# Two chained transformer blocks on one core: moving weight splits, norm tiles, states and heads between slots

### What is the reference?

```python
def second_block(x, mem, ...):
    h = rmsnorm(x, norm_mix)
    proj = h @ w_in                       # q k v z xbc dt gates
    attn = windowed_gqa_sink(q, k, v, attn_sink)     # 16 heads, 4 key heads
    ssd = ssd_branch(z, xbc, dt_raw, ...)
    merged = sigmoid(gate_a) * (attn @ w_attn_branch) + sigmoid(gate_b) * (ssd @ w_ssd_branch)
    x = x + merged @ w_out
    ...

def ssd_chunked(x, dt, A, Bm, Cm):        # forward, and again on the flipped sequence
    CB = einsum('bclgn,bcsgn->bcgls', Cc, Bc)
    Wd = CB[:, :, :, None] * segsum_exp(adt)                 # per head
    y_diag = einsum('bcgrls,bcsgrp->bclgrp', Wd, xdt)
    states = einsum('bcsgn,bcgrs,bcsgrp->bcgrpn', Bc, decay_states, xdt)
    # scan over 4 chunks of 128: prev = prev * chunk_decay + states
    y_off = einsum('bclgn,bcgrpn,bcgrl->bclgrp', Cc, prev, exp(a_cs))
```

### What does the change do?

Five lists of slots and one order change. The weight units of bc0 may be split two slots later (`more`). In bc0's normalization tile 1 is squared and scaled in slot -5 counted from bc0, tile 2 is scaled a slot later, which puts it behind the residual of the last tile in VectorE's loop, and the second turn of tile 1 is a slot later. In the first round the states start three slots later, then two, and the heads one; in the other rounds the first six states are one slot later. The second C-times-B product and the first two output turns are one slot later in all rounds. ScalarE does the rounding of finished attention tiles (A2S) ahead of the exponentials (A2_AT[1]) of the same slot.

```diff
--- before.py
+++ after.py
@@ -190,7 +190,9 @@
     first, free = zip(*[x for b in BLOCKS for x in uses(b)])
     at = []
     for j in range(N_UNITS):
-        s = -1 if j < 4 else max(free[j - NHL] + 1 if j >= NHL else 8, at[-1] + 1, first[j] - (8 if BLK["xq"].u0 <= j < BLK["xo"].u0 else 14))
+
+        more = 2 * (BLK["bc0"].u0 <= j < BLK["xs0"].u0)
+        s = -1 if j < 4 else max(free[j - NHL] + 1 + more if j >= NHL else 8, at[-1] + 1, first[j] - (8 if BLK["xq"].u0 <= j < BLK["xo"].u0 else 14))
         assert s < first[j], (j, s, first[j])
         at.append(s)
     return at, first
@@ -277,6 +279,11 @@
         base = s0(name) - 12 + 4 * t
         turn = base + 4 + late + (0, 0, 2, 2 - late)[t]
         N_S0.append(base + 1 + (t < 3)), N_S1.append(base + 2), N_HN.append(base + 3 + late), N_TR.extend([turn, turn + 1])
+
+
+N_S0[9] = N_S1[9] = N_HN[9] = s0("bc0") - 5
+N_HN[10] += 1
+N_TR[19] += 1
 for t in range(2):
     base = s0("wa0") + 3 + t
     N_S0.append(-1), N_S1.append(base), N_HN.append(base + 3), N_TR.extend([base + 6 + t, base + 7 + t])
@@ -324,21 +331,23 @@
 CV_AT, TH_AT, SL_AT = when(CV_T), when([s + 3 for s in CV_T]), when([s + 4 for s in CV_T])
 TN_T = [s + (7 if i % 8 < 2 else 6 if i % 8 < 6 else 8) for i, s in enumerate(CV_T)]
 TN_T[1] += 2
-TN_T[5] += 1
+TN_T[4] += 1
+TN_T[5] += 2
 TN_AT, TC_AT = when(TN_T), when([s + 1 for s in TN_T])
-CM_T = [x + s for x in X0 for s in (6, 26)]
+CM_T = [x + s for x in X0 for s in (6, 27)]
 CM_T[0] += 3
 CM_AT, CE_AT = when(CM_T), when([s + (1 if g % 2 == 0 else 2) for g, s in enumerate(CM_T)])
-HD_T = [x + 12 + 4 * r for x in X0 for r in range(8)]
+HD_T = [x + 12 + 4 * r + (x == X0[0]) for x in X0 for r in range(8)]
 HD_AT = [when([s + d for s in HD_T]) for d in (-6, 0, 1, 2, 3)]
 HD_AT += [when([s + d + (h % 8 == 7) for h, s in enumerate(HD_T)]) for d in (6, 7)]
-ST_T = [x + s for x in X0 for s in (15, 16, 20, 21, 25, 26, 36, 37, 40, 41, 45, 46)]
+ST_T = [x + s for x in X0 for s in (16, 17, 21, 22, 26, 27, 36, 37, 40, 41, 45, 46)]
+ST_T[:6] = [X0[0] + s for s in (18, 19, 22, 23, 27, 28)]
 ST_AT = [when([s + d for s in ST_T]) for d in (0, 2, 3)]
 OF_T = [x + s + k for x in X0 for s in (31, 49) for k in range(6)]
 OF_AT = [when([s + d for s in OF_T]) for d in (0, 1)]
 FN_T = [x + s for x in X0 for s in (40, 56)]
 FN_AT = [when([s + d for s in FN_T]) for d in (0, 2)]
-OU_T = [x + s for x in X0 for s in (45, 47, 62, 64)]
+OU_T = [x + s for x in X0 for s in (46, 48, 62, 64)]
 OU_AT = [when([s + d for s in OU_T]) for d in (0, 1)]
 ZT_AT = [when([s0(f"z{j}") + 12 + t + d + (t == 3) for j in range(4) for t in range(4)]) for d in (2, 3)]
 
@@ -1150,14 +1159,6 @@
                     if p >= 2:
                         o.wait_ge(s_pv2, p - 1)
                     e.activation(PTB[2 * (p % 2) + 1][:, 0:128 * nk], side[2][:, 0:128 * nk], ACT.Copy).then_inc(s_cpa2, 1)
-                for p in A2_AT[1].get(g, ()):
-                    f, lo_k, nk = attend2(p)
-                    m = ST_A[p]
-                    o.wait_ge(s_mx2, p + 1)
-                    for x in range(2):
-                        s = SC[2 * (p % 2) + x]
-                        e.activation(s[:, 0:128 * nk], s[:, 0:128 * nk], ACT.Exp, bias=st(m + 2 + x), accum_out=st(m + 4 + x)).then_inc(s_ex2, 1)
-                    e.activation(st(m + 6, 2), st(m + 6, 2), ACT.Exp).then_inc(s_ex2, 1)
                 for i in A2C_AT.get(g, ()):
                     o.wait_ge(s_pv2, 4 * i + 4)
 
@@ -1174,6 +1175,14 @@
                         o.wait_ge(s_pv2, 4 * i + 4)
                         src = side[3][:, :].rearrange("p (k t) -> p k t", k=4)
                     e.activation(hH[:, k, 128 * q:128 * q + 128], src, ACT.Copy).then_inc(s_ahi2, 1)
+                for p in A2_AT[1].get(g, ()):
+                    f, lo_k, nk = attend2(p)
+                    m = ST_A[p]
+                    o.wait_ge(s_mx2, p + 1)
+                    for x in range(2):
+                        s = SC[2 * (p % 2) + x]
+                        e.activation(s[:, 0:128 * nk], s[:, 0:128 * nk], ACT.Exp, bias=st(m + 2 + x), accum_out=st(m + 4 + x)).then_inc(s_ex2, 1)
+                    e.activation(st(m + 6, 2), st(m + 6, 2), ACT.Exp).then_inc(s_ex2, 1)
                 for k in MH_AT.get(g, ()):
 
                     o.wait_ge(s_mg, k + 1)
```

### What does the profiler show before the change?

The page is one execution under the profiler, slowest core; times in us unless marked ns, Lnnn a source line. Parts: engine busy times, 40 slices in busy tenths (PEclk is TensorE's granted clock), DMA queues, the critical chain, the costliest instruction groups (busy, mean ns, idle before and its releaser), DMA issues.

```text
span 1868.5 us, 24006 instructions
## 1 busy us (share of the span) xinstructions
PE 1823.9 (98%) x9282; PEld 1493.8 (80%) x9282; DVE 1074.0 (57%) x1907; ACT 814.2 (44%) x1600; POOL 228.0 (12%) x299
## 2 busy tenths in 40 slices
PE   7999999999999989999999999999999999999998
PEld 7778898888887878888878886667888888888887
DVE  5355544233445788897878946676645453333434
ACT  5355533222234565574645634554434442232333
POOL 1404000000000024143241330000110000000000
PEclk9999999999999999999999999999999999999999
DMA  7210333322332444443333353234444123222221
GB/s 238 79 57 27 113 125 102 101 91 90 94 98 75 145 128 136 122 138 127 125 133 124 124 198 108 80 104 137 110 155 148 57 82 111 91 91 91 91 90 68
DMA packets 128241, 205.65 MB, mean 110 GB/s; under 512 B 26480, under 2 KB 58416, under 8 KB 127488
## 3 DMA queue, kind: packets, MB, share of 16 engines
q1 hardware_dynamic: 119088, 167.09, 28.4%
q0 software_dynamic: 8464, 34.93, 5.4%
q10 hardware_dynamic: 576, 2.10, 0.3%
HBM read 191.37 MB, written 12.71 MB: 109 GB/s over the span
## 4 chain that ended last, share of the span: by engine, by line
PE 73%; DVE 16%; ACT 6%; issue 3%; POOL 1%; DMA 0%; DVEq 0%; ACTq 0%; POOLq 0%
PE m L1942 12%; PE m L1944 12%; PE m L1943 12%; PE m L1953 8%; PE m L1955 8%; PE m L1954 8%; DVE lo L1272 3%; PE s L2086 3%; DVE X L1626 2%; DVE X L1615 2%; PE m L2064 2%; ACT X L1129 1%; PE m L2065 1%; PE m L2066 1%; ACT hi L825 1%
## 5 line engine op out<-in xcount | busy, mean ns | idle before, releaser
L1942 PE MATMUL m<-hH,hi 128*128 128x512 f32 (+1 forms) x1392 | 532.2, 382 | 5.8 <-DVE rl L1380 2.0
L1944 PE MATMUL m<-hH,lo 128*128 128x512 f32 (+1 forms) x1392 | 509.9, 366 | 0.0
L1943 PE MATMUL m<-hL,hi 128*128 128x512 f32 (+1 forms) x1392 | 509.0, 366 | 0.0
L1272 DVE TENSOR_TENSOR lo<-raw,hi 128x1024 fp32r<-128x1024 f32 x299 | 369.0, 1247 | 163.5 <-ACT hi L825 163.0
L825 ACT ACTIVATE hi<-raw 128x1024 fp32r<-128x1024 f32 x299 | 309.0, 1050 | 231.1 <-PE m L1955 118.9
L1942 PEld LDWEIGHTS m<-hH,hi 128*128 128x128 f32 x1392 | 263.4, 189 | 54.0 <-issue 5.4
L1944 PEld LDWEIGHTS m<-hH,lo 128*128 128x128 f32 x1392 | 263.1, 189 | 43.5
L1943 PEld LDWEIGHTS m<-hL,hi 128*128 128x128 f32 x1392 | 263.7, 189 | 39.9 <-issue 1.0
L1953 PE MATMUL m<-hi,hH 128*128 128x512 f32 (+1 forms) x320 | 134.6, 421 | 0.0
L1955 PE MATMUL m<-hi,hL 128*128 128x512 f32 (+1 forms) x320 | 122.5, 383 | 0.0
L1954 PE MATMUL m<-lo,hH 128*128 128x512 f32 (+1 forms) x320 | 122.1, 382 | 0.0
(11 more groups left out here) (312 smaller groups left out, 2807.0 us busy)
## 6 DMA issues: line engine op xcount, KB each, us to landing
raw<-in_w_in_dram SPq DMA_DIRECT2D x72, 512.0 KB, 3.7
raw<-in_w_down_dram SPq DMA_DIRECT2D x54, 512.0 KB, 3.7
hn<-scr_cs_dram POOLq DMA_DIRECT2D x32, 512.0 KB, 4.1
raw<-in_w_up_dram SPq DMA_DIRECT2D x32, 512.0 KB, 4.6
raw<-in_w_gate_dram SPq DMA_DIRECT2D x44, 256.0 KB, 2.8
raw<-in_w_up_dram SPq DMA_DIRECT2D x44, 256.0 KB, 3.1
raw<-in_w_in_dram SPq DMA_DIRECT2D x33, 256.0 KB, 3.1
raw<-in_w_out_dram SPq DMA_DIRECT2D x16, 512.0 KB, 3.7
```

Of the source, the lines that this page charges most:

```text
L1272: e.tensor_tensor(d, r, h.bitcast(F32), ALU.subtract).then_inc(s_lo, 1)
L1942: e.matmul(bank, wh[:, kk, c], h[:, k, q], start=k == 0, stop=False)
L1943: e.matmul(bank, wh[:, kk, c], l[:, k, q], start=False, stop=False)
L1944: x = e.matmul(bank, wl[:, kk, c], h[:, k, q], start=False, stop=k == kt - 1)
```

### What were the times without the change?

| | before |
|---|---|
| median of three runs | 1870.01 us (1869.65 to 1870.51) |
| profiled execution, its time / its span | 1870.29 us / 1868.5 us |
| TensorE matmul busy | 1823.9 us (98%) |
| VectorE busy | 1074.0 us (57%) |
| ScalarE busy | 814.2 us (44%) |
| GpSimd busy | 228.0 us (12%) |
| chain that ended last | TensorE 73%, VectorE 16%, ScalarE 6%, issue 3% |

### What was predicted before the run?

TensorE was taken to bound the kernel, with only its idle time, about 45 us, to be won. The terms 4 + 3.5 + 4 = 11.5 us off 1870.0 gave 1858.5 us, range 1853.5 to 1864.5.

### Did it help?

Change in run time: -0.25%.

| | before | after |
|---|---|---|
| median of ten runs each | 1870.31 us | 1865.19 us (1864.85 to 1866.95) |
| ratio, with 95% interval | | 0.9975 (0.9967 to 0.9983) |
| profiled execution, its time / its span | 1870.29 / 1868.5 us | 1864.95 / 1863.1 us |

The kernel is faster by 5.1 us, with an interval of 3.2 to 6.2 us; 11.5 us were forecast.

What follows compares the result with a forecast made beforehand.

Steps and rivals of the forecast that it cites:

- TensorE, 98% busy, bounds the kernel, and only its idle time can be won: Whole kernel: TensorE is busy 1823.9 of 1868.5 us, so only its idle time, about 45 us, can be won.
- 4 us of 6.0 at the first B and C block: First B and C block: late evacuation (1.8 us) and two normalized tiles (4.2 us) come earlier; 4 of 6.0 us won.
- as was feared: First B and C block: the split for the third weight unit may be late; no size of its own given.
- 3.5 us of 5.6 in the first round: First round: moving mask transposes (1.1 us) and the first state product (4.5 us) later wins 3.5 of 5.6 us.
- the next limit: First round: TensorE coming 5.6 us earlier meets the second head's decay tile, ready at 682.3 us, 2.4 us before TensorE took it.
- 4 us of 8.1 in the other rounds and in attention: Other rounds and attention: waits for gain product, probability copies, states and turned tiles, 8.1 us at most; 4 us won.
- counter-case: bc0 and all four rounds: late weights, offset products pushed some 1 us each; nothing won, 1873 us; slower had chance 0.03.

### Why was the prediction right in direction and wrong in size?

**The main cause of the small gain: in the first of the four state-space rounds VectorE's chain of work is nearly as long as TensorE's, so once TensorE's waits are moved away VectorE sets the pace.** 5.6 us of waits went there, and from the round's begin to its end the kernel after gained 0.1 us (read from the start of the same matmul in both traces: its lead went from 4.03 to 4.14 us). The second cause is in the three rounds behind it, where chunk states one slot later cost about 2 us: with them back in their old slots the kernel took 1863.24 us instead of 1865.19. The prediction counted TensorE's idle time as what can be won. But VectorE's queue in the first round is nearly full. VectorE in the kernel before, then in the kernel after (us, busy and instructions, clock, DMA share, GB/s):

```profile
625.00:735.00 110.00, 96.45 (x178) 0.98 0.41 124
```

```profile
625.00:735.00 110.00, 98.29 (x179) 1.00 0.43 135
```

In the kernel before, the chain of work that ended last comes to the first state product over VectorE, ScalarE and GpSimd, and then stays on TensorE until 698.9 us. A part of it (start, us, what):

```profile
672.27 1.14 POOL XW L1844
673.55 1.19 PE s L2263 x2
674.74 0.43 PE m L1953
679.00 0.23 PE m L1953
```

In the kernel after it stands mostly on VectorE from 640 to 726 us; a stretch of it almost without gaps, up to the wait for the second head:

```profile
669.29 0.69 DVE X L1628
669.99 1.02 DVE X L1586
671.01 0.67 DVE X L1560
671.70 0.75 DVE X L1563
672.45 1.05 DVE X L1635 x4
673.50 0.67 DVE X L1569
674.19 0.75 DVE X L1572
674.94 1.13 DVE lo L1281
676.08 0.39 DVE LOW L1609
676.47 1.77 DVE X L1624 x4
678.26 0.70 DVE X L1628
679.10 1.08 PE s L2280 x8
```

From one head's decay tile (L1628 at 669.29) to the next (678.26) VectorE works 9 us almost without a break on convolution taps, a mask, a weight split and the tile itself, and TensorE takes the tile 0.14 us after it is done. Two runs show what binds. With the states, heads and turned tiles of the first round put back in their old slots, the 4.5 us wait for the first state product returned, and the kernel took 1865.9 us instead of 1865.19, with executions that overlap; its chain then stays on TensorE to the round's end. With one convolution tap of four left out of that round, 6 us of VectorE's time, it took 1860.14 us. So a TensorE wait removed there only lets TensorE meet the next VectorE tile sooner, while in the kernel after VectorE's own time comes off nearly one for one. Less VectorE work with the moves undone was not tried.

Point by point, as the prediction put it:

- **TensorE, 98% busy, bounds the kernel, and only its idle time can be won.** True as an average of the whole program, and wrong as a price in the first round, where a second chain, VectorE's, stood right behind TensorE's. This is the step that failed. By the Trainium skill, Perfetto Trace Analysis, section Optimization Strategy, a kernel can have several regimes whose most-contended engine differs, each to be looked at by itself. By that rule, the traces agree in part: VectorE is busy 58% of the program and 98.29 of 110 us in this round, but TensorE with 103.52 us is still the busier one, so here the chain decides and not the busy share.
- **4 us of 6.0 at the first B and C block, as one VectorE queue of residual, scaling and split is too full for all of it.** The mechanism is right and the size too large: with the late splits and the moved normalization tiles alone the kernel took 1867.41 us against 1870.05, and the trace of the kernel after gains 2.5 us there. The evacuation wait of 1.8 us went; but a wait of 0.9 us for a weight's low part came, as was feared, and of 4.2 us of waits for normalized tiles 2.0 stayed. With the splits alone back in their old slots the wait for the evacuation returned (1.2 us) and the kernel took 1866.05 us, a difference that is not clear of noise, so how the gain divides between splits and tiles is open.
- **3.5 us of 5.6 in the first round, for chunk states and heads in later slots.** The 4.5 us wait for the first state product and the 1.1 us wait for the masks did go, and the second head's tile was named rightly as the next limit. What was mis-sized is the rest: TensorE now waits 2.3 us for two heads, 1.7 us for a weight split and 1.7 us for the last gain product instead of 0.6. From the round's begin to its end the lead went from 4.03 to 4.14 us, 0.1 us gained. Measured by undoing it, the part is worth 0.7 us or nothing. The prediction compared the gain with the next head's tile alone and not with VectorE's work up to the end of the round.
- **4 us of 8.1 in the other rounds and in attention.** Attention gave 1.55 us in the traces, as its wait for probability copies fell from 2.7 to 1.0 us: the rounding ahead of the exponentials alone made the kernel before 1.8 us faster (1868.63 against 1870.42). The other rounds gave nothing and lost 0.35 us. There waits of 1.5 us for the last gain products, 1.2 us for weighted states and 1.0 us for turned tiles went, and the waits for the offset products rose from 1.1 to 4.2 us and for the heads from 0 to 0.6. The prediction had this only as its counter-case (states later push the offset products, some 1 us a round), and it happened. With the states of these rounds back in their old slots the kernel took 1863.24 us, 1.95 less than with them; the offset waits fell only to 2.9 us, and what holds the rest is open, as the later C-times-B product and output turns were not tried alone.

The sum is then 2.5 + 0.1 + 1.2 = 3.8 us in the profiled pair (11.5 forecast), besides 1.5 us from an earlier full clock at the start that the change has no part in. The medians of ten runs each differ by 5.1 us, with 3.8 us inside their interval (3.2 to 6.2). Against the forecast 1.5 us are missing at bc0, 3.4 us in the first round and 2.8 us in the other rounds and attention together.

### What carries over to other kernels?

Before a wait is counted as a gain, look which other engine is busy almost without a break from that wait to the end of its stage, whichever engine ends the wait: moving the waiting work pays only until that engine's chain ends last, and from there on only less work on it pays. Find what is truly won by the lead at the same matmul in both traces, taken at the end of each stage: a lead that is 11 us in the middle of a stage can be 4 at its end. When work that others depend on is moved later in a repeated round, look at its consumer in every round: 3.7 us of waits removed in the three later rounds came back as 3.7 us of others.

### What did the hardware show beyond that?

**A wait can cost more than its length.** In each of the four traces with the 4.5 us wait for the first state product, the granted clock fell to half right at it or behind it for 3.4 or 6.8 us; in the four without it, it stayed full there. TensorE in the kernel before, then in the kernel after (us, busy and instructions, granted clock, DMA share, GB/s):

```profile
673.00:677.00 4.00, 3.45 (x9) 0.57 0.72 162
677.00:681.00 4.00, 4.00 (x23) 1.00 0.70 195
```

```profile
669.00:673.00 4.00, 2.96 (x17) 1.00 0.89 200
673.00:677.00 4.00, 4.00 (x22) 1.00 0.53 153
```

At 1.2 GHz instead of 2.4 the matmuls of the kernel before took 0.43 us in the chain instead of 0.23. The engine had been idle from 669.0 to 673.5 us before it. The Trainium skill, TensorE: Matmul & The Clock Gate, section "What's actually happening", says that the clock is set by how busy the engine has been recently, with two speeds; the trace agrees. What such a stretch costs is seen where only ScalarE's order in attention was changed: up to attention that is the kernel before, but its stretch was 6.8 us long:

```profile
677.00:681.00 4.00, 4.00 (x18) 0.71 0.53 177
```

It lost 1.5 us against the kernel before from the round's begin to its end. In the kernel before the slow stretch lies on the chain too (the matmul of 0.43 us at 674.74), so there it is paid. The change removed it together with the wait, and the lead still grew by only 0.1 us over the round, as VectorE's chain then ended last.

**GpSimd lengthens VectorE's work.** A weight split on VectorE takes 1.22 us as a rule. In the kernel after, one took 2.45 us. VectorE, then GpSimd (start, us, instruction):

```profile
704.60 2.45 DVE L1281 TENSOR_TENSOR lo<-raw,hi 128x1024 fp32r<-128x1024 f32 x1
710.14 1.22 DVE L1281 TENSOR_TENSOR lo<-raw,hi 128x1024 fp32r<-128x1024 f32 x1
```

```profile
704.65 0.75 POOL L1869 TENSOR_TENSOR LOW<-LOW,OT 128x256 f32<-128x256 f32 x1
705.35 0.61 POOL L1853 TENSOR_TENSOR XW<-XS,WST 128x256 f32<-128x256 f32 x1
```

The two GpSimd instructions take 1.3 us and lie within the split, which is 1.2 us longer. In the kernel after, the 252 splits that no GpSimd instruction overlaps took at most 1.23 us each. The Trainium skill, SBUF — State Buffer, section "Who interferes with whom", says that a VectorE instruction with two inputs in SBUF contends with a GpSimd instruction that reads it; the trace agrees. It can go the other way too: beside the split at 711.62 us, which took 1.21 us, the GpSimd instruction of L1869 took 1.64 us. The long split lies on the chain that ended last, so in a round that VectorE paces, state work on GpSimd is not free; what it costs the kernel was not measured.
